# Key transposes ahead of the query projection, the last expert's rows scattered by TensorE, and unused products round attention

**Profile.** The page is one execution under the profiler, slowest core; times in us unless marked ns, Lnnn a source line. Parts: engine busy times, 40 slices in busy tenths (PEclk is TensorE's granted clock), DMA queues, the critical chain, the costliest instruction groups (busy, mean ns, idle before and its releaser), DMA issues.

```text
span 1618.3 us, 22481 instructions
## 1 busy us (share of the span) xinstructions
PE 1483.9 (92%) x6600; PEld 1184.2 (73%) x6600; DVE 1292.6 (80%) x1396; ACT 988.1 (61%) x1284; POOL 98.5 (6%) x149
## 2 busy tenths in 40 slices
PE   6796879999976997899999999999999999999994
PEld 2584557777745666788888888888888888888883
DVE  5896649787664654898999989989899899899984
ACT  3355624344433732677778778778677777777772
POOL 3111111111010000000000000000000000000001
PEclk9797889999997798999999999999999999999997
DMA  9987139998554025799999999999999999999992
GB/s 339 396 318 271 58 126 326 313 345 302 194 221 169 1 88 212 272 378 362 395 384 366 393 379 371 396 377 371 393 376 373 394 374 373 381 375 375 390 373 93
DMA packets 216976, 501.40 MB, mean 310 GB/s; under 512 B 18449, under 2 KB 43233, under 8 KB 216929
## 3 DMA queue, kind: packets, MB, share of 16 engines
q1 hardware_dynamic: 192370, 425.04, 71.4%
q0 software_dynamic: 19760, 71.89, 12.1%
q10 hardware_dynamic: 4800, 3.90, 0.7%
HBM read 487.13 MB, written 13.63 MB: 309 GB/s over the span
## 4 chain that ended last, share of the span: by engine, by line
PE 84%; DVE 9%; DMA 4%; ACT 2%; issue 2%; POOL 0%; DVEq 0%; ACTq 0%; POOLq 0%
PE PS L1345 80%; DMA SHR<-in_ada_w 2%; DVE MOD L916 2%; PE PS L1691 2%; DVE WLO L904 1%; DVE HT_LO L957 1%; PE PS L1416 1%; DMA SHR<-toep_rows 1%; ACT WHI L576 1%; DVE ss L966 1%; DVE Q L975 0%; PE PS L1375 0%; DMA MOD<-in_ada_b 0%; DMA MOD<-y_rows,tok_row 0%; DVE sm L995 0%
## 5 line engine op out<-in xcount | busy, mean ns | idle before, releaser
L904 DVE TENSOR_TENSOR WLO<-WRAW,WHI 128x1024 fp32r<-128x1024 f32 x790 | 915.4, 1217 | 93.0 <-ACT WHI L576 92.9
L576 ACT ACTIVATE WHI<-WRAW 128x1024 fp32r<-128x1024 f32 x790 | 778.3, 1053 | 79.7 <-PE PS L1345 72.6
L1345 PE MATMUL PS<-WHI,HT_HI 128*128 128x512 f32 x1280 | 512.3, 400 | 30.9 <-DVE WLO L904 21.3
L1345 PE MATMUL PS<-WLO,HT_HI 128*128 128x512 f32 x1280 | 503.3, 393 | 0.0
L1345 PE MATMUL PS<-WHI,HT_LO 128*128 128x512 f32 x1280 | 430.4, 393 | 0.0
L1345 PEld LDWEIGHTS PS<-WHI,HT_HI 128*128 128x128 f32 x1280 | 243.6, 190 | 83.7 <-issue 18.9
L1345 PEld LDWEIGHTS PS<-WHI,HT_LO 128*128 128x128 f32 x1280 | 242.9, 190 | 52.3
L1345 PEld LDWEIGHTS PS<-WLO,HT_HI 128*128 128x128 f32 x1280 | 243.9, 191 | 48.5
L1345 PE MATMUL PS<-WHI,AT_HI 128*128 128x512 f32 x536 | 214.9, 401 | 6.0 <-DVE WLO L904 6.0
L1345 PE MATMUL PS<-WLO,AT_HI 128*128 128x512 f32 x536 | 209.9, 392 | 0.0
L1345 PE MATMUL PS<-WHI,AT_LO 128*128 128x512 f32 x536 | 209.8, 391 | 0.0
(11 more groups left out here) (185 smaller groups left out, 851.9 us busy)
## 6 DMA issues: line engine op xcount, KB each, us to landing
WRAW<-in_moe_w_in SPq DMA_DIRECT2D x448, 512.0 KB, 6.1
WRAW<-in_moe_w_out SPq DMA_DIRECT2D x224, 512.0 KB, 5.5
SHR<-in_ada_w POOLq DMA_DIRECT2D x80, 512.0 KB, 6.8
WRAW<-in_ffn_w_in SPq DMA_DIRECT2D x88, 256.0 KB, 6.8
WRAW<-in_a_w_qkv SPq DMA_DIRECT2D x24, 512.0 KB, 10.6
WRAW<-in_ffn_w_out SPq DMA_DIRECT2D x22, 512.0 KB, 4.8
SHR<-in_kv_ada_w POOLq DMA_DIRECT2D x16, 512.0 KB, 6.4
WRAW<-in_ada_w SPq DMA_DIRECT2D x16, 512.0 KB, 5.7
```

The lines of the kernel that those rows point to most:

```text
L576: nc.scalar.activation(WHI[:, u.split(k), :], WRAW[:, u.raw(k), :], ACT.Copy).then_inc(w_hi, 1)
L904: V_.tensor_tensor(WLO[:, u.split(k), :], WRAW[:, u.raw(k), :], f32(WHI[:, u.split(k), :]), ALU.subtract).then_inc(w_lo, 1)
L1345: return nc.tensor.matmul(out, a, b, start=start, stop=stop)
```

**Old kernel.**

| What | us |
|---|---|
| median of 3 runs (lowest, highest) | 1625.86 (1618.68, 1629.87) |
| the profiled execution | 1620.67 |
| its span | 1618.3 |
| PE, DVE, ACT, POOL busy | 1483.9, 1292.6, 988.1, 98.5 |
| 16 transposes of 128x128, started at 115.51 | 1.91 |
| second attention, start to start of two heads' transposes, 535.80 and 538.85 | 3.05 |
| second attention, from the head at 547.78 to that at 549.93 | 2.15 |
| one VectorE addition of the picked rows, 128x1024 | 1.28 |
| mean granted TensorE clock | 0.955 |

**Task.**

```python
for l in range(DEPTH):                       # DEPTH = 2
    mod = cond @ ada_w[l] + ada_b[l]
    sh_a, sc_a, g_a, sh_f, sc_f, g_f = jnp.split(mod, 6, axis=-1)
    h = modulate(rms_norm(x, norm_attn[l]), sh_a, sc_a)
    if l < N_A_LAYERS:
        y = diff_attention(h, ...)
    else:
        y = window_attention(h, ..., k_band, v_band, ...)
    x = x + g_a[:, None, :] * y
    h = modulate(rms_norm(x, norm_ffn[l]), sh_f, sc_f)
    y = swiglu(h, ...) if l % 2 == 0 else moe_swiglu(h, ...)   # d_ff 2816; 8 experts of 3584
    x = x + g_f[:, None, :] * y
    if l == N_A_LAYERS - 1:
        k_band, v_band = shared_window_kv(x, ...)
# moe: each token's two experts, weighted by a softmax of their two logits
out = jnp.zeros_like(t).at[buf_tok].add(y * buf_w[:, None])
```

**Patch.** The query projection of the second attention now comes after the key transposes on TensorE, and ScalarE copies the transposed keys after two splits instead of eight. The last expert's rows no longer go through HBM: a selection matrix that holds each slot's weight (SELW) is made at the first expert and transposed (SELT) at the last, and four fp32 products put the last expert's rows in token order, to be added to X; the rows of the other seven experts are gathered and added to X during the last expert's steps. The output is stored in four halves instead of two blocks. Unused products, 24, 24, 44 and 24, stand before the first attention, after it, after its output projection, and before the second attention. The fill of the row buffer in HBM is gone.

```diff
--- before.py
+++ after.py
-        Y_ROWS = nc.dram_tensor("y_rows", (N_EXP * TB * P, D), F32)
+        Y_ROWS = nc.dram_tensor("y_rows", ((N_EXP - 1) * P, D), F32)
...
+        SELW = SHR[:, 2048:2304].rearrange("p (i s) -> p i s", i=TB)
+        SELT = SHR[:, 2304:2560]
...
+        SCATTER = (5, 0)
...
+            def store(p):
+
+                for half in range(2):
+                    for i in range(TB):
+                        sp.wait_ge(out_ready, 2 * TB * p + TB * half + i + 1)
+                        cols = slice(half * 512, half * 512 + 512)
+                        sp.dma_start(out_v[:, i, cols], X[:, i, cols]).then_inc(out_stored, 16)
+                sp.wait_ge(out_stored, 32 * TB * (p + 1))
+
             moe_loads(0)
             over = overflow_flag(sp)
+            store(0)
             with sp.If(over > 0):
                 moe_loads(1)
+                store(1)
                 sp.nop()
-            for b in range(TB):
-                sp.wait_ge(out_ready, b + 1)
-                sp.dma_start(out_v[:, b, :], PICKED[b][1]).then_inc(out_stored, 16)
-            sp.wait_ge(out_stored, 16 * TB)
...
-            pool.wait_ge(cst_landed, 16)
-            for e in range(N_EXP):
-                row = (e * TB + 1) * P
-                pool.dma_start(Y_ROWS.ap()[row:row + P, :].rearrange("p (r n) -> p r n", r=2),
-                               CST[:, 0:512].unsqueeze(1).broadcast_to([P, 2, 512])).then_inc(y_filled, 16)
...
-                for e in range(N_EXP):
+                for e in range(N_EXP - 1):
                     if e + 2 < N_EXP:
                         pool.wait_ge(g_psum, N_EXP * p + e + 2)
                         gathered(XG, H_ROWS, slot_tok[:, e + 2:e + 3], xg_landed)
                     pool.wait_ge(ey_ready, N_EXP * p + e + 2)
-                    row = (e * TB + p) * P
-                    pool.dma_start(Y_ROWS.ap()[row:row + P, :], Y).then_inc(y_stored, 16)
-                    pool.wait_ge(y_stored, 16 * (N_EXP * p + e + 1))
+                    if p and e == 0:
+                        for i in range(TB):
+                            pool.wait_ge(picked[i], 32)
+                    pool.dma_start(Y_ROWS.ap()[e * P:(e + 1) * P, :], Y).then_inc(y_stored, 16)
+                    pool.wait_ge(y_stored, 16 * ((N_EXP - 1) * p + e + 1))
+                pool.wait_ge(rows_ready, p + 1)
+                if p:
+                    pool.wait_ge(x_picked, 2 * TB)
+                for i in range(TB):
+                    for k in range(2):
+                        gathered(PICKED[i][k], Y_ROWS, tok_row[:, 2 * i + k:2 * i + k + 1], picked[i])
...
             u = Units(U_BQ)
-            hi(u, *range(0, 8))
+            hi(u, 0, 1)
             transposed(0, lambda n: KBT[:, 2 * n:2 * n + 2, :].rearrange("p j k -> p (j k)"), 4,
                        range(0, 2), kbt_psum)
-            hi(u, *range(8, 13))
+            hi(u, *range(2, 13))
...
-                with act.Fori(0, E_STEPS - 1) as j:
+                step(Units(base + e * E_STEPS * E_UNITS), e * E_STEPS + 1)
+                step(Units(base + (e * E_STEPS + 1) * E_UNITS), e * E_STEPS + 2)
+                act.wait_ge(selt_psum, p + 1)
+                nc.scalar.activation(SELT, PS[:, 7, 0:TB * P], ACT.Copy).then_inc(selt_ready, 1)
+                with act.Fori(2, E_STEPS - 1) as j:
                     step(Units(base, e * E_STEPS + j, E_UNITS), j + (e * E_STEPS + 1))
+                hi(Units(base + (MOE_STEPS - 1) * E_UNITS), *range(0, 4))
                 at(MOE_STEPS - 1)
-                hi(Units(base + (MOE_STEPS - 1) * E_UNITS), *range(0, 4))
...
+                    at, share, part, valid = pick[:, 0, :], pick[:, 1, :], pick[:, 2, :], pick[:, 3, :]
+                    at3, part3, valid3 = (v.rearrange("p (i e) -> p i e", i=TB) for v in (at, part, valid))
+                    expert = iota[:, 0:N_EXP].unsqueeze(1).broadcast_to([P, TB, N_EXP])
+                    chain(V_.tensor_scalar(valid, pos2, 0.0, None, ALU.is_ge))
+                    chain(V_.scalar_tensor_tensor(valid, pos2, float(P), valid, ALU.is_lt, ALU.mult))
+                    chain(V_.scalar_tensor_tensor(valid3, expert, float(N_EXP - 1), valid3, ALU.is_lt, ALU.mult))
+                    chain(V_.scalar_tensor_tensor(at3, expert, float(P), pos, ALU.mult, ALU.add))
+                    chain(V_.tensor_tensor(at, at, valid, ALU.mult))
+                    chain(V_.tensor_tensor(share, wt2, valid, ALU.mult))
                     for k in range(2):
-                        chain(V_.tensor_scalar(chosen, rank2, float(k), None, ALU.is_equal))
-                        chain(V_.tensor_tensor(part, chosen, at, ALU.mult))
+                        chain(V_.scalar_tensor_tensor(part, rank2, float(k), share, ALU.is_equal, ALU.mult))
+                        chain(V_.tensor_reduce(small[:, 12 + 2 * k:14 + 2 * k], part3, axis=AX, op=ALU.add))
+                        chain(V_.scalar_tensor_tensor(part, rank2, float(k), at, ALU.is_equal, ALU.mult))
                         chain(V_.tensor_reduce(small[:, 8 + 2 * k:10 + 2 * k], part3, axis=AX, op=ALU.add))
...
+                def selw():
+                    e = N_EXP - 1
+                    for i in range(TB):
+                        V_.tensor_scalar(SELW[:, i, :], iota, pos[:, i, e:e + 1], wt[:, i, e:e + 1],
+                                         ALU.is_equal, ALU.mult).then_inc(selw_ready, 1)
+
+                def add_picked(n):
+                    i, k = n // 2, n % 2
+                    dve.wait_ge(picked[i], 32 * (p + 1))
+                    if p:
+                        dve.wait_ge(out_stored, 32 * TB)
+                    if k:
+                        dve.wait_ge(x_picked, 2 * TB * p + n)
+                    V_.scalar_tensor_tensor(X[:, i, :], PICKED[i][k], tok_w[:, 2 * i + k:2 * i + k + 1], X[:, i, :],
+                                            ALU.mult, ALU.add).then_inc(x_picked, 1)
...
-                if not p:
-                    rows()
+                rows()
+                selw()
...
-                steps(e, e - 1)
+                turn = e * E_STEPS
+                step(Units(base + turn * E_UNITS), turn + 1, e - 1)
+                for j in range(1, E_STEPS - 1):
+                    step(Units(base + (turn + j) * E_UNITS), turn + j + 1)
+                    if j >= 2:
+                        add_picked(j - 2)
+                assert E_STEPS - 3 == 2 * TB
+                lo(Units(base + (MOE_STEPS - 1) * E_UNITS), 0, 1)
                 at_lo(MOE_STEPS - 1)
-                lo(Units(base + (MOE_STEPS - 1) * E_UNITS), *range(0, 4))
-                y(e, base + (MOE_STEPS - 1) * E_UNITS + E_OUT)
+                lo(Units(base + (MOE_STEPS - 1) * E_UNITS), 2, 3)
+
+                dve.wait_ge(w_used, base + (MOE_STEPS - 1) * E_UNITS + E_OUT)
+                dve.wait_ge(y_stored, 16 * (N_EXP - 1) * (p + 1))
+                dve.wait_ge(x_picked, 2 * TB * (p + 1))
+                for half in range(2):
+                    cols = slice(half * 512, half * 512 + 512)
+                    V_.tensor_tensor(Y[:, cols], PS[:, 3 + half, :], MOD[:, MOD1[5], cols], ALU.mult
+                                     ).then_inc((ey_half, ey_ready)[half], 1)
+                for half in range(2):
+                    cols = slice(half * 512, half * 512 + 512)
+                    for i in range(TB):
+                        dve.wait_ge(sc_psum, 2 * TB * p + TB * half + i + 1)
+                        V_.tensor_tensor(X[:, i, cols], X[:, i, cols], PS[:, SCATTER[i] + half, :], ALU.add
+                                         ).then_inc(out_ready, 1)
...
-            for i in range(TB):
-                dve.wait_ge(picked[i], 32)
-                chain(V_.scalar_tensor_tensor(PICKED[i][0], PICKED[i][0], tok_w[:, 2 * i:2 * i + 1], X[:, i, :],
-                                              ALU.mult, ALU.add))
-                V_.scalar_tensor_tensor(PICKED[i][1], PICKED[i][1], tok_w[:, 2 * i + 1:2 * i + 2], PICKED[i][0],
-                                        ALU.mult, ALU.add).then_inc(out_ready, 1)
...
+            def keep_clock(bank, count):
+
+                for _ in range(count):
+                    mm(PS[:, bank, :], HT_HI[:, 0, 0:P], HT_HI[:, 0:2, :].rearrange("p k s -> p (k s)"))
...
-                    for _ in range(2):
-                        mm(PS[:, 7, :], HT_HI[:, 0, 0:P], HT_HI[:, 0:2, :].rearrange("p k s -> p (k s)"))
+                    keep_clock(7, 2)
...
             pe.wait_ge(qkt_ready, 8)
+            keep_clock(3, 24)
             attention("A")
             mod_sums(2, MOD0[2], 4)
             pe.wait_ge(attn["A"]["o_ready"], TB * HEADS)
             mod_sums(3, MOD0[3], 6)
+            keep_clock(0, 24)
             ht_transposes(Q, h_ready, (3, 4))
             pe.wait_ge(ht_lo, 8)
             pe.wait_ge(mod_ready, 4)
             project(Units(U_WO), 0, 4)
             mod_sums(4, MOD0[4], 0)
+            keep_clock(3, 44)
...
-            project(Units(U_BQ), 0, 4)
```

(40 more changed lines are left out.)

**Effect.** Faster: a run takes 1.0% less time than it did.

The changed kernel took 1606.59 us (median of 4, 1604.12 to 1613.74) beside 1626.76 us of the kernel before on the same chip: ratio 0.9897, 95% interval 0.9864 to 0.993, that is 11 to 22 us less and 17 at the centre (the two medians are 20.2 us apart). Forecast were 27.8 us less, with 1608 us as the upper end. The ratio, taken of the 1625.9 us from which the forecast was worked out, gives 1609.1 us, just above that end. The profiled executions took 1604.12 and 1620.67 us, with spans of 1602.3 and 1618.3 us, so the two traces differ by 16.0 us.

A forecast was written before the change was run, and what follows sets the result against it. Took the order of waits in three places, not the bulk of weight splitting and products, to set the time: 6.5 + 5 + 4.5 + 14.3 - 2.5 = 27.8 us off 1625.9 gives 1598 us, range 1589 to 1608.

The forecast's parts named there:

- the clock that the unused products were to hold: Gaps in the first layer and before the second attention: unused products keep TensorE at full clock, worth 9.5 us.
- Second attention: Second attention: 24 unused products hold the clock; query transposes gain 1.8 us, first heads about 4, taken as 5 us.
- First layer: Around the first layer's attention and before its dense products: three groups of unused products save 4.5 us together.
- Key transposes first: Before the second attention: with key transposes ahead of the query projection, ScalarE's splits fit beside it, saving about 6.5 us.
- The end: From VectorE's scaling of the last expert's output: the tail shrinks from 21.2 us to 8.4, saving 12.8.
- The last splits: In the last expert: its last splits come earlier, saving about 1.5 us.
- The charge for VectorE's added work: MoE: four additions between VectorE's splits and more small operations at the first expert cost 2.5 us.

**Why the prediction was wrong: the clock that the unused products were to hold.**

**The outcome.** The change made the kernel about 17 us faster (ratio 0.9897, 0.9864 to 0.993; the medians are 1606.6 us and 1626.8) where 27.8 were forecast. The gain comes from two of its three parts. With the last expert's part alone the kernel took 1616.3 us against 1628.7 (ratio 0.9911), with the key transposes' move alone 1621.3 (0.9962), and with both and no unused products 1609.0 (0.9889). Adding the products left 0.9897: they brought nothing that the runs can tell from zero. They stood in the forecast with 9.5 us, and that is the main step that failed. The cause: they held the full clock through the gaps, but the next thin work or wait of TensorE behind them brought the half clock all the same.

**Second attention: 5 us forecast from 24 unused products.** The forecast took the half clock there for a consequence of the empty gap in front. The products did keep the clock through the gap, and the 16 query transposes took 1.97 us instead of 3.7. But from 518 to 522 us TensorE had only the first three heads' logits, between waits for VectorE and ScalarE. That stretch, with 0.7 to 1.0 us of work in every 2 us, is what stood before the fall to the half clock (1.2 GHz), and the fall came as before. The timeline of the changed kernel:

```profile
515.92 1.97 PE L1430 MATMUL PS<-CST,Q 128*128 128x128 f32 x16 [2.06 <-DVE Q L988]
519.09 0.71 PE L1391 MATMUL PS<-MOD,Q 64*128 64x128 f32 x8 [1.20 <-ACT Q L643]
520.17 0.49 PE L1391 MATMUL PS<-MOD,Q 64*128 64x128 f32 x4 [0.37 <-DVE S L1002]
521.16 0.49 PE L1391 MATMUL PS<-MOD,Q 64*128 64x128 f32 x4 [0.49 <-DVE S L1002]
522.11 0.57 PE L1467 MATMUL PS<-CST,S 128*128 128x128 f32 x2 [0.46 <-ACT S L658]
522.33 1.20 PE L1391 MATMUL PS<-HT_HI 128*128 128x512 f32 x2
```

The unused pair takes 1.20 us at 522.33, against 0.71 for such a pair at 545.00, at the full clock: the fall can be read from the durations alone. With ten more products and so no gap at all before the transposes, the clock fell just the same. Only with unused products between the logits and in the first heads as well did it stay at 1.00 from 516 to 560 us. Even that gained nothing measurable: the attention took 45.8 us, against 46.6 with the 24 products alone, and the kernel 1606.3 us (ratio 0.987), against 1606.6 (0.9872) with only the ten more products in the gap. The Trainium skill, "TensorE: Matmul & The Clock Gate", section "What's actually happening", says that the array's clock is set by how busy the array has been recently. The falls here agree with it. The way back shows that busy in the profile is not enough: TensorE was busy without a pause from 534 us on and the half clock stayed until 539 us here, and until 562 us in another kernel's trace. The forecast asked only what stood in the gap and not what came behind it.

**First layer: 4.5 us forecast, nothing measured.** Three groups stand there. The 24 products behind the first attention were to delay the transposes by 0.5 us and save 2. The projection behind them starts 13.7 us after the modulation sums instead of 12.8, and takes 23.7 us instead of 24.2 without the products: 0.9 lost, 0.5 gained, and the projection starts where it did (189.68 and 189.65 us). The 44 products behind the output projection were to save 2 us at the dense layer's start. They did keep the clock in the gap (1.00 instead of 0.70), and the first 48 products fell from 12.80 to 11.19 us; but then TensorE waited 3.0 us, as it had before, and the next 24 took 7.36 us instead of 5.73. The half-clock stretch had moved by 15 us: the two pieces together take 18.55 us after and 18.53 before. In three other traces with the 44 products not even the first piece got shorter: the clock fell between 229 and 232 us, behind a further wait of 2.55 us, the 48 products took 12.8 us, and the two pieces 18.5. Without the products they took 18.5 us in two traces, and 21.3 in two others, where a second stretch at half clock came; four traces of each are too few to say whether the products prevent that. The group of 24 before the first attention left a wait of 6.8 us in front of it, where 11.2 had been, and the attention began at half clock as before. It left the attention, from its first head's transposes to the modulation sums, at 31.6 us instead of 32.2.

**Key transposes first: 6.5 us forecast, 6.2 measured** with this part alone (3 to 9 by the interval: 0.9944 to 0.9979). The query transposes start 7.5 us after the projection's end instead of 14.8, and the transposes ahead of the projection cost 0.75 us. The five splits now lie beside the projection. This step was right, with the reason given.

**The end: a tail of 8.4 us forecast, 11.8 measured** (21.2 before). (The forecast's own terms, 0.7, four times 0.94, 0.7 and 3.1, add up to 8.3.) VectorE's scaling, the four fp32 products (3.69 us) and the last addition came out as forecast, 5.2 us in all. Behind the last addition 6.6 us followed instead of the 3.1 taken over from the kernel before. The four stores of half rows land later: SyncE waited 3.4 us for the last one, against 2.3 for the last of two whole blocks, though the bulk of its bytes had moved 2 us before. And the branch round the second pass, at 1574.0 us before and hidden there, now stands behind the stores, at 1599.5. With the branch moved ahead of the stores, the stretch from the last addition to the end was 6.1 us instead of 7.3, so it costs 1.2 us. That leaves about 1 us behind the landing (1.4 us in all there, 0.4 in the kernel before) for which no cause is shown. The Trainium skill, "Runtime: NRT & Kernel Launch", section "Instruction fetch mechanics", says that a taken branch to code not yet in the engine's instruction memory has to wait for it to be fetched. The DMA view agrees with it: from the last addition's start on it has five instruction packets in the changed kernel and three with the branch moved. But no run shows them as the cause. The branch was visible in the diff, and the forecast did not read it.

**The last splits: 1.5 us forecast, 1.6 in the traces.** From the last expert's last transposes to its last 24 products it is 1.85 us instead of 3.42. **The charge for VectorE's added work: 2.5 us forecast, about 1.2 in the traces**, all of it the small operations for the rows and the selection matrix at the first expert (6.7 us instead of 5.5 from the last operation before them to the next products). The four additions of 1.28 us in the last expert's steps cost nothing: from the first expert's step to the last transposes it is 932.4 us after and 932.7 before, since VectorE had room: it stood idle 13.3 of the last 117.9 us of that in the kernel before, and 7.0 after.

**How the shortfall adds up.** Forecast 27.8. Less 9.5 for the clock and 3.4 for the tail, plus 1.3 for the smaller charge, gives 16.2; the traces differ by 16.0 and the timed ratio says 17. That 16.2 and 16.0 lie so close is partly luck. In the traces the second attention is 0.7 us shorter after, and the output projection behind it 1.4 us longer, because its first products ran at half clock; the sum has neither, and the forecast had no term for the second. The longer projection stands in all six traces with the last expert's part and in neither of the two without it, and its cause is open.

The traces alone would have been a weak witness. With the same instructions up to its end (in the changed kernel and in that with the branch moved) the second attention took 46.6 and 52.3 us, and over the traces with a thin start the half clock ended anywhere from 536 to 562 us. The profiled execution of the kernel before was a short one (47.3 us; 1620.67 us in all, against a median of 1628.7 in 17 runs). It is the timed runs with the parts taken out that settle the worth of the products. Their intervals leave room for a few microseconds either way (the medians, 1609.0 us without and 1606.6 with them, are 2.4 apart), not for 9.5.

**What to carry to other kernels.**

Unused products in a gap hold the clock only as far as the gap reaches. Before they are given a price, look at what TensorE does right behind them: thin work or another wait there brings the half clock all the same, and the loss moves instead of going away. They also stand in the engine's program order, so a group sized to end with the gap delays whatever becomes ready early.

When the last stage is shortened, read everything that now stands behind the last store, branches too, and time the stores in their new shape. Take the terms of a sum apart by their own runs where one profile's clock varies by more than a term is worth.

**What was not expected of the hardware.**

The half-clock stretch in the second attention ended at 539, 552 and 536 us in three executions with the gap filled and a thin start (it began at 519 to 522 us), and at 545, 551, 551 and 562 us in four without the products (it began in the gap in three of them, at 510 to 514 us, and in the fourth, with the key transposes' move alone, it ended at 521 and came again at 524). So its length varied from 17 to 48 us between nearly the same programs, with TensorE busy without a pause from 534 us on. Busy at the half clock did not bring the full clock back soon, and what ends the stretch stays open.

With enough unused products the mean granted clock reached 0.979 (0.972 with the change, 0.959 without the products), and the time hardly followed: 1606.3, 1606.6 and 1609.0 us (ratios 0.987, 0.9897 and 0.9889). The products take engine time themselves: the 38 that made the start of the second attention dense come to 8.7 us, by 0.23 us each (an estimate), and with them and the full clock throughout it took 45.8 us, against 46.6 in the changed kernel's trace with 17 us at the half clock.
